# Choosing ScalarE's root table ahead of a wait, and loading the last norm's row behind the routing

**Trace summary.** The page is one execution under the profiler, slowest core; times in us unless marked ns, Lnnn a source line. Parts: engine busy times, 40 slices in busy tenths (PEclk is TensorE's granted clock), DMA queues, the critical chain, the costliest instruction groups (busy, mean ns, idle before and its releaser), DMA issues.

```text
span 2962.9 us, 34242 instructions
## 1 busy us (share of the span) xinstructions
PE 2832.2 (96%) x13288; PEld 2344.1 (79%) x13288; DVE 2052.1 (69%) x2900; ACT 1691.6 (57%) x2275; POOL 33.0 (1%) x55
## 2 busy tenths in 40 slices
PE   7999999999989999999999899899899899898998
PEld 6888888788877888888888688777688788777786
DVE  5677655657777889988998755496755554686553
ACT  5556544555557777777777654446444443554543
POOL 0000000000000000000000000000000000000000
PEclk9999999999999999999999999999999999999999
DMA  6434555544448999999999955444455555443552
GB/s 231 155 130 143 171 185 185 171 156 141 135 170 311 345 350 353 357 343 352 353 354 346 325 169 184 164 165 151 140 186 185 173 184 193 152 156 130 176 184 102
DMA packets 173657, 633.63 MB, mean 214 GB/s; under 512 B 19520, under 2 KB 19520, under 8 KB 173488
## 3 DMA queue, kind: packets, MB, share of 16 engines
q1 hardware_dynamic: 170752, 621.88, 60.8%
q0 software_dynamic: 2736, 9.49, 0.9%
HBM read 629.20 MB, written 2.10 MB: 213 GB/s over the span
## 4 chain that ended last, share of the span: by engine, by line
PE 88%; DVE 8%; ACT 2%; issue 1%; DMA 1%; SPq 0%; DVEq 0%; ACTq 0%; POOLq 0%
PE ps L1399 26%; PE ps L1401 26%; PE ps L1400 26%; DVE wlo L780 2%; PE ps L1530 2%; DVE CA L1273 2%; PE ps L1610 1%; PE ps L1657 1%; PE ps L1431 1%; PE ps L1516 1%; PE ps L1517 1%; DVE Z L1360 0%; DMA raw<-in_W 0%; ACT whi L317 0%; DVE X L1210 0%
## 5 line engine op out<-in xcount | busy, mean ns | idle before, releaser
L780 DVE TENSOR_TENSOR wlo<-raw,whi 128x1024 fp32r<-128x1024 f32 x1182 | 1386.6, 1222 | 487.9 <-ACT whi L317 481.5
L317 ACT ACTIVATE whi<-raw 128x1024 fp32r<-128x1024 f32 x1182 | 1186.7, 1057 | 492.3 <-PE ps L1401 489.4
L1399 PE MATMUL ps<-whi,XH 128*128 128x512 f32 (+1 forms) x2064 | 818.6, 397 | 28.6 <-DVE XL L799 16.2
L1401 PE MATMUL ps<-whi,XL 128*128 128x512 f32 (+1 forms) x2064 | 805.0, 390 | 0.0
L1400 PE MATMUL ps<-wlo,XH 128*128 128x512 f32 (+1 forms) x2064 | 804.9, 390 | 0.0
L1399 PEld LDWEIGHTS ps<-whi,XH 128*128 128x128 f32 x2064 | 391.2, 190 | 114.5 <-DVE XL L799 19.1
L1401 PEld LDWEIGHTS ps<-whi,XL 128*128 128x128 f32 x2064 | 390.9, 189 | 82.2
L1400 PEld LDWEIGHTS ps<-wlo,XH 128*128 128x128 f32 x2064 | 391.6, 190 | 76.6 <-issue 0.5
L1399 PE MATMUL ps<-whi,XEH 128*128 128x512 f32 x704 | 281.5, 400 | 1.4 <-DVE XEL L1061 1.4
L1401 PE MATMUL ps<-whi,XEL 128*128 128x512 f32 x704 | 275.9, 392 | 0.0
L1400 PE MATMUL ps<-wlo,XEH 128*128 128x512 f32 x704 | 274.7, 390 | 0.0
(11 more groups left out here) (366 smaller groups left out, 2635.7 us busy)
## 6 DMA issues: line engine op xcount, KB each, us to landing
raw<-in_W SPq DMA_DIRECT2D x1182, 512.0 KB, 4.9
GP<-in_ffn_post_g POOLq DMA_DIRECT2D x4, 512.0 KB, 3.9
X<-in_x SPq DMA_DIRECT2D x1, 1024.0 KB, 5.1
skew<-RB POOLq DMA_DIRECT2D x4, 256.0 KB, 2.8
RB<-skew POOLq DMA_DIRECT2D x8, 128.0 KB, 6.0
GP<-in_mix_post_g POOLq DMA_DIRECT2D x2, 512.0 KB, 4.2
out<-X SPq DMA_DIRECT2D x1, 1024.0 KB, 4.0
mload<-in_cum_sums POOLq DMA_DIRECT2D x1, 768.0 KB, 8.7
```

What stands on the lines that cost most here:

```text
L317: act.activation(k.whi[:, slot, part], k.raw[:, at, part], ACT.Copy).then_inc(*k.up("act_hi"))
L780: dve.tensor_tensor(k.wlo[:, at, part], k.raw[:, at, part], k.whi[:, slot, part], ALU.subtract).then_inc(*k.up("dve_lo"))
L1399: pe.matmul(ps, xh, k.whi[:, slot, cols], start=first, stop=False)
L1401: mm = pe.matmul(ps, xl, k.whi[:, slot, cols], start=False, stop=last)
```

**Old kernel.**

- median of three runs: 2966.77 us
- the profiled execution: 2964.75 us, span 2962.9 us
- granted TensorE clock: 0.98
- TensorE (PE) busy: 2832.2 us, 96%
- VectorE (DVE) busy: 2052.1 us, 69%
- ScalarE (ACT) busy: 1691.6 us, 57%
- GpSimd (POOL) busy: 33.0 us, 1%
- chain that ended last: PE 88%, DVE 8%, ACT 2%, issue 1%, DMA 1%

**Reference program.**

```python
def rms_norm(x, w):
    xf = x.astype(jnp.float32)
    y = xf * lax.rsqrt(jnp.mean(xf * xf, axis=-1, keepdims=True) + EPS)
    return (y * w.astype(jnp.float32)).astype(x.dtype)

def first_block(...):
    ...
    for layer in range(DEPTH):
        h = rms_norm(x, norm_mix[layer])
        x = x + hybrid_mixer(h, ...)
        h = rms_norm(x, norm_ffn[layer])
        x = x + swiglu(h, ...)        # layer 0
        x = x + moe_swiglu(h, ...)    # layer 1
    return rms_norm(x, final_norm)

def second_block(...):
    for l in range(DEPTH):
        h = swiglu_ffn(rmsnorm(x, ffn1_pre_g[l]), ffn1_w_gu[l], ffn1_w_down[l])
        x = x + 0.5 * rmsnorm(h, ffn1_post_g[l])
        h = mixing_sublayer(rmsnorm(x, mix_pre_g[l]), ...)
        x = x + rmsnorm(h, mix_post_g[l])
        h = swiglu_ffn(rmsnorm(x, ffn2_pre_g[l]), ffn2_w_gu[l], ffn2_w_down[l])
        x = x + 0.5 * rmsnorm(h, ffn2_post_g[l])
    return x
```

**Patch.** A method `root_table` takes the root of the one column `eps` into an unused column of `small`. ScalarE calls it at the start of four of the norms in front, ahead of the wait for the end of the expert layer, and ahead of the wait at the start of each of the six norms behind. GpSimd waits for `e.xn` instead of the end of the expert layer before it issues the load of `final_norm` into GB; the loads that stand behind it in its program (`gm_wsT`, `pool_w_2`, `gm_v_g_2`) follow it.

```diff
+        self.rooted = sm[:, 28:29]
...
+    def root_table(self):
+
+        k = self.k
+        self.eng.activation(k.rooted, k.eps, ACT.Sqrt)
+
     def norm_in(self, tag, gain):
 
         act, k = self.eng, self.k
+        if tag in ("m0.n", "f0n", "m1.n", "e.n"):
+            self.root_table()
         self.turned(tag, gain)
...
             act.wait_ge(*k.at("x2.end_dve"))
+        self.root_table()
         act.wait_ge(*k.at("x.end_dve"))
...
         junk = flat(k.XH[:, 0:4, :])
+        self.root_table()
         act.wait_ge(*k.at(ready))
...
                 pool.dma_start(k.RB[:, t, h, :], k.skewed(h, t)).then_inc(*k.up("d_rb", "rb", 16))
-        pool.wait_ge(*k.at("x.end_pe"))
-        pool.wait_ge(*k.at("x.end_dve"))
+        pool.wait_ge(*k.at("e.xn"))
         pool.dma_start(k.GB[:], k.a["final_norm"].rearrange("(o d) -> o d", o=1).broadcast_to([P, D])).then_inc(*k.up("d_fin", "fin.g", 16))
```

**Forecast.** The prediction took TensorE, busy for 96% of the span, to bound the kernel. Savings of 7.7 + 1.2 + 5.5 = 14.4 us, with nothing added, gave 2966.8 - 14.4 = 2952.4 us, range 2949.5 to 2956.0 us.

**After the run.** About level: a run takes 0.2% less time than it did.

| | before | after |
|---|---|---|
| median of 20 runs each | 2965.43 us | 2959.94 us (2957.27 to 2963.14) |
| ratio | | 0.998, 95% interval 0.9974 to 0.9986 |
| profiled execution | 2964.75 us, span 2962.9 us | 2957.27 us, span 2955.4 us |
| TensorE busy | 2832.2 us | 2831.0 us |
| ScalarE busy | 1691.6 us | 1693.8 us |

The ratio gives a gain of 5.9 us, between 4.2 and 7.7 us. 14.4 us were forecast. The profiled execution after is the fastest of its 20, so its span flatters the change by some 2 us. Two slow executions at a low mean clock are left out of every ratio, one of the kernel before (5030.55 us, 0.656) and the profiled one of the kernel without the first root (3605.45 us, 0.748), of whose trace only the first 20 us are read.

The account below looks back on a forecast made before the run.

Parts of the forecast that it names:

- Six table loads behind matmuls: At the six norms behind a feed-forward or mixer: loads moved into ScalarE's idle time save 1.28 us each, 7.7 us.
- The load ahead of the routing: At the norm ahead of the routing: its 1.28 us table load leaves the chain, 1.2 us saved.
- The last norm of the first network: At the expert layer's end: with row and table loaded early, scaling starts near 1695.5, not 1700.96; 5.5 us saved.
- the extra root of one column: At the norms with early roots: the added root instruction runs in idle time and adds nothing.
- the strongest way to the other side: Among the experts: early loads delay weights beyond the gains, kernel ends at 2973 us; slower by over 0.2% had 0.01.

**Why the prediction was wrong.**

The sign was right, the size was not. 14.4 us were forecast, 5.9 us were measured (4.2 to 7.7), and 2959.94 us lie above the range's upper end of 2956.0. The prediction gave 0.95 to "faster by over 0.2%"; the ratio of 0.998 lies on that border.

The main cause: nearly all of the gain comes from six table loads moved ahead of waits (6.5 us when they were moved alone). The end of the first network gave 2.0 us in place of 5.5, because two pauses stand there in which the engines seem to fetch instructions, and two costs that the sum put at nothing took 3.0 us, 1.0 at the first norm and 2.0 where the early loads land. The lag below is how much later a TensorE matmul starts than the same matmul in the kernel before.

**Six table loads behind matmuls, 7.7 us: right where they stand.** With these six roots alone the kernel took 2960.03 us against 2967.08, 6.5 us less (interval 3.9 to 9.2), and VectorE's six waits for the root fell from 10.3 to 2.6 us. In that kernel's trace each of the five such norms with matmuls behind it puts TensorE 1.3 us ahead, and stretches of lower clock between them take back some 2 us of the 7.7. The Trainium skill, "ScalarE: Activation LUTs", section "What ACT_TABLE_LOAD costs", says that a load takes about 1283 ns, and with a drain some 2.66 us; the trace agrees with the first, 1.28 us in each of the loads, and what a moved load gave back was 1.28 us too.

**The load ahead of the routing, 1.2 us: right, but most of it did not last.** The routing's products with the gains start 12.35 us behind the start of the layer's last addition before and 11.11 us after, 1.24 us sooner. Of this 0.8 us went again at once. The chain before and then after, with TensorE's stretches from 888 us (its busy time stands behind the 4.00, its granted clock is the third number from the end):

```profile
884.83 2.48 DVE XN L1161 x2
888.39 5.29 PE ps L1657 x32
888.00:892.00 4.00, 3.61 (x19) 3.61 (x20) 1.76 (x11) 0.09 (x1) 0.00 (x0) 0.57 0.00 0
892.00:896.00 4.00, 2.59 (x19) 2.25 (x19) 2.11 (x3) 2.81 (x4) 0.00 (x0) 1.00 0.00 0
```

```profile
884.91 2.48 DVE XN L1171 x2
888.47 6.08 PE ps L1667 x32
888.00:892.00 4.00, 3.53 (x16) 3.54 (x17) 1.83 (x11) 0.00 (x0) 0.00 (x0) 0.50 0.00 0
892.00:896.00 4.00, 2.59 (x19) 2.40 (x17) 1.38 (x2) 2.03 (x3) 0.00 (x0) 0.85 0.00 0
```

The 32 matmuls that gather the experts' rows took 6.08 us in place of 5.29, with the clock at 0.50 and then 0.85 in these stretches, where it had been 0.57 and 1.00.

**The last norm of the first network, 5.5 us: the step that failed, and the largest miss.** The prediction took the transfer of the norm's row of gains and ScalarE's table load for the only two things between the end of the expert layer and the scaling with that row, and put the scaling right behind the reciprocal. It started 6.27 us behind the layer's end instead of 8.31: 2.0 us gained, 3.5 us missing. Two pauses that the prediction had no term for stood there. Between the experts and this norm ScalarE, VectorE, TensorE and SyncE jump over the code of a second expert pass.

- ScalarE stood 5.07 us behind its jump. The early root sits behind it, so its table load began at 1693.46 us, 0.23 us ahead of the layer's end, and the squares began 1.18 us behind that end where it had been 0.04. What the move saved behind the squares it lost in front of them: the reciprocal came 3.93 us behind the end, before 3.87.
- VectorE stood 2.17 us between reciprocal and scaling. The row before the change hid that: its transfer landed at 1698.46 us, and 2.45 us of issue followed it.

With the conditional pass taken out of the program both pauses vanished, the scaling started 2.79 us behind the end, and the kernel took 2956.23 us against 2967.08. With 24 idle fills at the start of VectorE's program, which only move the later instructions, VectorE's pause vanished alone. So it is shown that ScalarE's pause belongs to the conditional pass, and VectorE's to the place of its instructions. That both are the fetching of instructions is inferred, from a packet of the instruction queue that starts 1.56 us ahead of the table load and one that starts 1.73 us ahead of the scaling. The Trainium skill, "Runtime: NRT & Kernel Launch", section "Instruction fetch mechanics", says that a taken branch to code outside the fetched window must wait for a transfer; by the 5.07 us and the instruction packet within them the trace agrees. It also says that crossing from one block to the next in sequence is mostly hidden; if VectorE's pause is such a crossing, it was not hidden here, 2.2 us, with 3.9 us of idle waiting just ahead of it, and the measurement decides. Whether VectorE's pause needs the jump as well is open.

The trace of the kernel before had this in plain sight: VectorE's last addition, ScalarE's squares and the scaling in the timeline, which ends the scaling's idle time by issue and not by a transfer, and a piece of issue of its own behind the row's transfer in the chain.

```profile
1691.43 1.22 DVE L1068 TENSOR_TENSOR X<-ps,X 128x1024 f32<-128x1024 f32 x1 [0.21 <-PE ps L1681]
1692.69 1.06 ACT L605 ACTIVATE XN<-X 128x1024 f32<-128x1024 f32 x1 [5.32 <-DVE X L1068]
...
1700.96 2.48 DVE L1192 SCALAR_TENSOR_TENSOR X<-X,small,GB 128x1024 f32<-128x1024 f32 x2 [4.28 <-issue]
```

```profile
1698.46 0.03 issue
1698.49 0.02 DVEq L1190
1698.51 2.45 issue
```

The row had landed at 1698.46 us and the scaling started at 1700.96. ScalarE's pause could not be seen there, as its line puts the 5.32 us of idle time down to VectorE. A packet of the instruction queue starts at 1690.45 us in that trace too; if ScalarE's next instruction could follow it by 1.6 us, as after the change, it was ready some 0.6 us before the layer ended (an estimate from these rows).

**"Nothing is added, as the extra root of one column runs in idle time": wrong at the first norm.** There ScalarE arrives when it has rounded the last of the first weights, with the transposes long done, so the 1.28 us load and 0.20 us root put off TensorE's first matmul from 19.66 to 20.77 us. Without that one root it started at 19.74 us. ScalarE after the change, and TensorE's first matmul before it:

```profile
16.80 1.28 ACT L336 ACT_TABLE_LOAD   x1
```

```profile
19.66 0.80 PE L1399 MATMUL ps<-whi,XH 128*128 128x512 f32 x1 [8.83 <-DVE XL L799]
```

**The early loads among the experts: named as the strongest way to the other side, priced at more than all the gains, and left out of the sum.** The cost was real and small. About 1 MB issued at 921 us met the stream of the experts' weights; ScalarE waited 4.6 us in six waits for weights, where before it had none (and 2.1 us in five with the loads moved away), and TensorE lost 2.0 us at 934 to 945 us. ScalarE and TensorE after the change, from 900 to 945 us:

```profile
ACT whi L318 <- DMA raw<-in_W: 4.6, 6, 1.9
PE ps L1409 <- DVE wlo L790: 1.5, 2, 1.1
```

With the same loads issued at 1592 us that step was gone and none took its place. Two kernels, the one before and the one with the six roots alone, have a stretch of granted clock 0.50 near 906 to 908 us. The five others whose traces can be read there have 1.00, whether the row is loaded at 921 us or at 1592, and get 1.6 us ahead by it. Those five come into the experts 0.3 to 0.9 us later than the kernel before; what decides over that stretch stays open.

The account: 6.5 (six loads, as timed) + 1.2 (routing) + 2.0 (last norm) - 1.0 (first norm) - 2.0 (landing) = 6.7 us, and with the clock's - 0.8 at the gathers and + 1.6 near 907 us 7.5 us, inside the measured 4.2 to 7.7 but near its end. The 6.5 us alone are uncertain by 2.7 us either way, so this sum tests no single term; the terms rest on the traces. Short stretches of lower TensorE clock behind 1710 us differ from trace to trace: with only the row's load changed, and nothing behind 1703 us, the lag on the kernel before ran from -1.2 us there to +1.0 us at the end.

**What to carry to other kernels.**

Choosing a ScalarE table ahead of a wait gives the whole load back only where the engine truly stands in that wait. Ask of each place what ScalarE did just before: at a start it may be the last to arrive, and behind a jump its idle time may be fetching, though the row puts it down to the engine that released it last. When a transfer is to be taken off a chain, read the piece behind its landing too; "issue" there does not go away with the transfer. Loads moved early should land where the stream beside them is ahead of its use: here 1 MB cost 2.0 us at 921 us, where ScalarE waited 2.1 us for weights even with the loads moved away, and nothing at 1592 us, where it did not wait for them.

**What was not expected of the hardware.**

- The jump over the code of the second expert pass cost ScalarE 5.07 us (5.23 and 4.90 in two other runs), with one instruction packet that started 1.56 to 1.60 us ahead of the first instruction behind it. The packet started only 3.5 us after the pause began. The 16 DMA engines were full of weights then (100.1% from 1689 to 1693.4 us); whether the fetch waited for them was not tested.
- A pause between two neighbouring instructions of VectorE cost 2.17 to 2.48 us in five kernels (in two of them behind the landing of the row), with an instruction packet that started 1.73 to 1.90 us ahead of the second, though VectorE had been idle 2.8 to 3.9 us just before the first. 24 fills at the program's start removed it.
- A pause cut by 1.2 us did not bring TensorE's full clock sooner: the 32 gathers behind it ran 0.8 us longer.
